# Mixture-of-experts kernel: the experts taken in an order sorted on chip by row count, 32-row parts for the small ones

## The chip, the cores and the metric

The kernel runs on one core of a Trainium2 chip. The metric is the device time of one launch in microseconds (us), as the median of several launches. A core has a matrix engine (PE, TensorE), with a weight-load side (PEld), a vector engine (DVE), a scalar engine (ACT), GpSimd (POOL), a queue engine that only issues transfers here (SP), and 16 DMA engines between HBM and the on-chip memory SBUF. PE writes to PSUM, 8 banks of 128 x 512 f32.

## The reference, cut to what matters

One layer: a mixer sub-layer (conditioned norm, stick-breaking attention, pooling, projections), then a top-4-of-32 expert sub-layer over 256 tokens of width 1024, all in float32:

```
logits = xt @ router_w + router_b            # 256 x 32
top_v, top_i = lax.top_k(logits, 4); gates = softmax(top_v)
...
gu = xb @ w_gu[e] + b_gu[e]                  # 1024 -> 2048, per expert
gate, up = jnp.split(gu, 2, axis=-1)
gate = jnp.minimum(gate, 7.0); up = jnp.clip(up, -7.0, 7.0)
act = (up + 1.0) * gate * jax.nn.sigmoid(1.702 * gate)
y = act @ w_dn[e] + b_dn[e]                  # 1024 -> 1024
...
x = x + gate2 * rmsnorm(sum over the 4 experts of gate * y)
```

Each expert has 8 MB of gate/up weights and 4 MB of down weights. How many tokens an expert gets is only known once the router has run. For the inputs timed here the reference's router gives, for experts 0 to 31, these row counts: 22 47 52 8 26 35 33 25 30 28 17 25 26 59 20 44 24 23 8 8 40 51 32 35 26 67 51 26 50 48 23 15. They sum to 1024. Expert 25 (67 rows) alone has more than 64.

## The kernel before, in words

The mixer runs first, and the router behind it. Then the experts run in index order, in **chunks** of 64 rows (`CAP`): an expert with more than 64 rows takes several chunks. There are 33 chunks here, since expert 25 takes two.

One chunk on PE is, in this order: `gate_up` (8 units of 1 MB of weights, each 4 matmuls of 64 stationary columns by 512; with the **scatter** of the chunk before, 4 matmuls, behind unit 4), `gather` of the next chunk's rows, `turn_pick`, `biases` (of the next chunk), `turn_act`, `turn_x`, and `down` (4 units of 1 MB, each 4 matmuls). A float32 matmul stands as two instructions in the trace. DVE clips and multiplies the hidden values (`activate`), adds the scattered rows to the sum (`accumulate`), and builds the one-hot tiles that gather and scatter rows (`picks`, `gated_picks`). ACT does the sigmoid and the copies out of PSUM.

Weights have 16 slots of 1 MB: 8 for gate/up, which every expert uses in turn, and 4 + 4 for down, for even and odd places (`parity`; for even ones two transfers of 2 MB). SP issues all weight transfers, in program order, and each waits until the last chunk that reads the slot's old contents is through with that unit (`gu_used`, `dn_used`). The first 16 units (gate/up of expert 0, down of experts 0 and 1) are issued during the mixer. From then on the order on SP is gu1, gu2, dn2, gu3, dn3, and so on (gu for gate/up, dn for down, 8 and 4 units).

Between the router and chunk 0 the row counts (`nchunk`) become on-chip tables: `base` (first chunk of each expert, chunks of each, last chunk before each), read into registers by PE, SP, ACT and DVE, and `chunk_e`, `chunk_c` (which expert and which part a chunk is), read by DVE. `keep_busy` gives PE matmuls whose results nobody reads.

Of the kernel before, what the change touches and what calls it, by code (L numbers as in the profile page):

```python
# [5 lines left out]
P = 128  # L6
# [3 lines left out]
BANK = 512  # L10
# [11 lines left out]
MAX_CHUNKS = EXPERTS + SEQ * TOP_K // CAP  # L22
# [6 lines left out]
for _name, _width in (("ident", P), ("ones", P), ("quad", 4), ("tri_neg", P), ("ones_neg", P),  # L29
                      ("band0", len(WINDOWS) * SEQ), ("band1", len(WINDOWS) * P), ("before", P),  # L30
                      ("slot", CHUNKS * P), ("expert", EXPERTS), ("row_of", EXPERTS + 1), ("before_e", EXPERTS + 1), ("passed", CHUNKS - 1),
                      ("chunk", LIST)):
    CONSTS[_name] = (_at, _at + _width)
    _at += _width
# [50 lines left out]
def build(nc, x, c, ada_w, ada_b, pre1_g, post1_g, pre2_g, post2_g, w_in, pool_w, pool_b, pool_scale,  # L85
# [8 lines left out]
    with ctx:  # L94
# [47 lines left out]
        nchunk = sb("nchunk", [EXPERTS, 4])  # L142

        over_by = sb("over_by", [EXPERTS, LIST])
        base = sb("base", [1, 3 * EXPERTS + 1], i32)
# [10 lines left out]
        def col(name, a=0, b=None):  # L156
# [6 lines left out]
        slot = k("slot").rearrange("p (c s) -> p c s", s=P)  # L163
# [33 lines left out]
        actT = area2[:, 3072:3584].rearrange("p (j s) -> p j s", s=P)  # L197
# [10 lines left out]
        GATE, UP, GATHER, DOWN, TURN, XTURN = range(6)  # L208
# [20 lines left out]
                 "mask_ready", "gate_ready", "rank_done", "count_done", "nchunk_ready", "base_done",  # L229
# [77 lines left out]
        def _(sp):  # L307
# [63 lines left out]
            def gate_up_after(e):  # L371

                last = sp.value_load(base[0:1, bass.ds(e + 2 * EXPERTS, 1)], min_val=0, max_val=MAX_CHUNKS)
# [4 lines left out]
            def down_after(e, parity):  # L378

                last = sp.value_load(base[0:1, bass.ds(e + (2 * EXPERTS - 1), 1)], min_val=0, max_val=MAX_CHUNKS)  # L380
# [22 lines left out]
        def _(pe):  # L403
# [271 lines left out]
            keep_busy(1, GATHER)  # L675
# [6 lines left out]
            for t in range(TT):  # L682
                last = mm(ps[0:EXPERTS, 4, 0:1], mask[:, t, :], ones[:, 0:1], start=(t == 0), stop=(t == 1))
            last.then_inc(s["count_done"], 1)
# [17 lines left out]
            outs = [(ps[CAP * h:CAP * h + CAP, bank, :], (2 * bank + h) * BANK)  # L702
                    for bank in (GATE, UP) for h in range(2)]

            def biases():

                for o, c0 in outs:
                    mm(o, esel, bgu_parts[:, c0:c0 + BANK], start=True, stop=False)
# [8 lines left out]
            def scatter(n, end=False):  # L717
# [3 lines left out]
                pe.wait_ge(m["acc_ready"], n + 1)  # L721
                for t in range(TT):
# [7 lines left out]
            def gate_up(g, e):  # L730

                for kk in range(GU_UNITS):
# [4 lines left out]
                    for o, c0 in outs:  # L737
                        last = mm(o, xg[:, kk % 4, (kk // 4) * CAP:(kk // 4 + 1) * CAP], slot_at(at)[:, c0:c0 + BANK],  # L738
                                  start=False, stop=(kk == GU_UNITS - 1))
# [4 lines left out]
            def turn_act(g):  # L744
# [3 lines left out]
                for i in range(4):  # L748
                    last = nc.tensor.transpose(ps[:, TURN, i * P:(i + 1) * P], act_sb[:, i * P:(i + 1) * P], ident)  # L749
                last.then_inc(m["turned"], 1)  # L750

            def down(g, e, parity):
# [3 lines left out]
                for u in range(DN_UNITS):  # L756
# [4 lines left out]
                    for r in range(2):  # L761
                        lhs = actT[:, 2 * rest + r, half * CAP:(half + 1) * CAP]
# [6 lines left out]
            def chunk(g, e, turn, parity):  # L769

                gate_up(g, e)
# [10 lines left out]
            gather(0)  # L782
            pe.wait_ge(bgu_rounded, 3)
            biases()
            pe.wait_ge(s["nchunk_ready"], 1)
            mm(ps[0:1, 5, 0:EXPERTS + 1], nchunk[:, 0:1], k("before_e")[0:EXPERTS, :], start=True, stop=True)
            mm(ps[0:1, 5, EXPERTS + 1:2 * EXPERTS + 1], nchunk[:, 0:1], ident[0:EXPERTS, 0:EXPERTS],
               start=True, stop=True).then_inc(s["base_done"], 1)
            mm(ps[0:EXPERTS, 4, 8:9], k("before_e")[0:EXPERTS, 1:EXPERTS + 1], nchunk[:, 0:1], start=True, stop=True)\
                .then_inc(s["ends_done"], 1)  # L790
            pe.wait_ge(s["base_ready"], 2)
            turn_x(0)
            pe.wait_ge(s["over_ready"], 1)
            mm(ps[0:1, GATHER, 0:LIST], ones[0:EXPERTS, 0:1], over_by[:, :], start=True, stop=True)
            mm(ps[0:1, GATHER, 128:128 + LIST], nchunk[:, 0:1], over_by[:, :], start=True, stop=True)\
                .then_inc(s["chunks_done"], 1)
            turn_pick(0)
            with pe.Fori(0, EXPERTS // ROUND) as rnd:
                for r in range(ROUND):
                    first = pe.value_load(base[0:1, bass.ds(rnd * ROUND + r, 1)], min_val=0, max_val=MAX_CHUNKS)  # L800
                    n = pe.value_load(base[0:1, bass.ds(rnd * ROUND + (r + EXPERTS + 1), 1)], min_val=1,
                                      max_val=CHUNKS)
                    with pe.Fori(0, n) as c:
                        chunk(first + c, rnd * ROUND + r, rnd, r)
# [6 lines left out]
        def _(act):  # L811
# [231 lines left out]
            with act.Fori(0, total) as g:  # L1043
# [5 lines left out]
                A(actT, ps[:, TURN, :].rearrange("p (j s) -> p j s", s=P), ACT.Copy).then_inc(m["actT_ready"], 1)  # L1049
# [519 lines left out]
```

## Time and profile before

| | us |
|---|---|
| median of 3 launches | 1189.07 (1187.97 to 1189.66) |
| the profiled execution, its time | 1191.83 |
| the profiled execution, its span | 1190.1 |
| PE busy in the span | 1093.8 |
| DVE busy | 403.9 |
| ACT busy | 194.8 |

The profile's times count from the span's start. Its groups of instructions carry the line of the code, the engine and the tiles written and read. The weight stream is the queue of SP. In the table of windows, "DMA" is the mean busy share of the 16 DMA engines, so that a share of 1 over a stretch says that the stream never paused. "PEclk" is the granted clock of PE: 1.00 is 2.4 GHz and 0.50 is 1.2 GHz.

### The profile page before, as it was taken

What the parts mean: (1) busy time and instruction counts of PE and PEld (TensorE: products, weight loads), DVE (VectorE), ACT (ScalarE), POOL (GpSimd) and SP (SyncE); (2) the same over time, 40 slices, a digit from 0 to 9 for tenths busy, and PEclk for the clock granted to TensorE, in tenths of its full rate; (3) what the DMA queues carried; (4) which work ended last, traced back from release to release, by engine and by line L of the source; (5) the groups of instructions that cost most, each with busy time, mean ns of one, the idle gap of its engine ahead of it and who ended that gap; (6) DMA issues with size and microseconds to landing.
All of it is one profiled execution on the core that took longest, in us unless ns stands there. A gap on an engine that the chain in (4) does not pass through costs nothing.

```text
span 1190.1 us, 14717 instructions
## 1 busy us (share of the span) xinstructions
PE 1093.8 (92%) x5125; PEld 444.9 (37%) x5126; DVE 403.9 (34%) x664; ACT 194.8 (16%) x311; POOL 10.1 (1%) x13
## 2 busy tenths in 40 slices
PE   4999979799999999999999999999999999999996
PEld 2877567333333333333333333333333333333332
DVE  0775594522232333222222222222222222222225
ACT  2674223300000111000000000000000000100002
POOL 0010000000000000000000000000000000000000
PEclk9999989899999999999999999999999999999999
DMA  9996493879999999999999999999999988999993
GB/s 367 389 332 257 156 355 139 346 302 425 422 424 422 424 422 424 422 424 422 424 422 424 421 425 422 425 422 424 422 424 422 424 373 328 420 425 421 425 421 133
DMA packets 66857, 455.84 MB, mean 383 GB/s; under 512 B 7638, under 2 KB 8634, under 8 KB 18682
## 3 DMA queue, kind: packets, MB, share of 16 engines
q1 hardware_dynamic: 64416, 453.14, 92.5%
q10 hardware_dynamic: 2426, 2.49, 0.7%
q8 instruction: 10, 0.16, 0.1%
q14 instruction: 5, 0.04, 0.0%
HBM read 454.56 MB, written 1.05 MB: 383 GB/s over the span
## 4 chain that ended last, share of the span: by engine, by line
PE 51%; DMA 28%; DVE 9%; SPq 5%; ACT 4%; issue 2%; ACTq 0%; DVEq 0%
DMA ring<-in_w_gu 27%; PE ps L738 24%; PE ps L764 11%; PE ps L724 3%; SPq L331 3%; SPq L337 2%; DVE area L1417 2%; PE ps L511 1%; PE ps L513 1%; PE ps L512 1%; DVE area L1414 1%; DVE area L1411 1%; PE ps L749 1%; ACT area L1045 1%; ACT area L1049 1%
## 5 line engine op out<-in xcount | busy, mean ns | idle before, releaser
L738 PE MATMUL ps<-ring,area 128*64 128x512 f32 x1848 | 422.4, 599 | 23.1 <-DMA ring<-in_w_gu 20.7
L1437 DVE TENSOR_TENSOR merged<-merged,ps 128x2048 f32<-128x2048 f32 x33 | 75.5, 2287 | 565.0 <-PE ps L724 565.0
L738 PEld LDWEIGHTS ps<-ring,area 128*64 128x64 f32 x1848 | 129.5, 137 | 305.8 <-issue 257.1
L764 PE MATMUL ps<-late,area 128*64 128x512 f32 x512 | 113.4, 595 | 5.2 <-ACT area L1049 5.2
L1045 ACT ACTIVATE area<-area 128x512 f32<-128x512 f32 x33 | 20.8, 630 | 564.4 <-DVE area L1411 564.4
L724 PE MATMUL ps<-ye,area 64*128 64x512 f32 x272 | 67.6, 615 | 0.7 <-ACT ye L1051 0.7
L764 PE MATMUL ps<-area 128*64 128x512 f32 x272 | 62.1, 598 | 5.6 <-ACT area L1049 5.6
L691 PE MATMUL ps<-x_sb,area 128*64 128x512 f32 x272 | 65.5, 603 | 0.9 <-DVE area L1391 0.9
L1148 DVE TENSOR_TENSOR w_lo<-ring,w_hi 128x1024 fp32r<-128x1024 f32 x42 | 52.1, 1251 | 35.4 <-ACT w_hi L904 35.3
L764 PEld LDWEIGHTS ps<-late,area 128*64 128x64 f32 x512 | 36.5, 137 | 71.8 <-issue 68.6
L738 PE MATMUL ps<-late,area 128*64 128x512 f32 x264 | 63.1, 598 | 0.0
L1051 ACT ACTIVATE ye<-ps 128x512 f32<-128x512 f32 x33 | 19.7, 597 | 239.7 <-PE ps L764 239.7
L904 ACT ACTIVATE w_hi<-ring 128x1024 fp32r<-128x1024 f32 x42 | 43.7, 1056 | 65.2 <-PE ps L513 20.8
L1411 DVE TENSOR_SCALAR area<-ps 128x512 f32<-128x512 f32 x33 | 22.8, 692 | 83.7 <-PE ps L738 83.7
L511 PE MATMUL ps<-w_hi,act_hi 128*128 128x512 f32 x96 | 38.7, 404 | 2.7 <-DVE w_lo L1148 2.7
L749 PE MATMUL ps<-const,area 128*128 128x128 f32 x132 | 21.7, 287 | 20.4 <-DVE area L1417 20.4
L724 PEld LDWEIGHTS ps<-ye,area 64*128 64x128 f32 x272 | 23.4, 186 | 44.4 <-issue 42.8
L513 PE MATMUL ps<-w_hi,act_lo 128*128 128x512 f32 x96 | 38.1, 397 | 0.0
L512 PE MATMUL ps<-w_lo,act_hi 128*128 128x512 f32 x96 | 38.0, 395 | 0.0
L1427 DVE TENSOR_TENSOR area<-ps,fac 128x256 f32<-128x256 f32 x68 | 28.6, 421 | 25.0 <-PE ps L714 25.0
L1417 DVE SCALAR_TENSOR_TENSOR area<-area 128x512 f32<-128x512 f32 x33 | 34.4, 1041 | 1.1
L691 PEld LDWEIGHTS ps<-x_sb,area 128*64 128x64 f32 x272 | 19.8, 138 | 39.4 <-issue 39.4
(218 smaller groups left out, 886.8 us busy)
## 6 DMA issues: line engine op xcount, KB each, us to landing
ring<-in_w_gu SPq DMA_DIRECT2D x224, 1024.0 KB, 24.4
late<-in_w_dn SPq DMA_DIRECT2D x32, 2048.0 KB, 27.6
late<-in_w_gu SPq DMA_DIRECT2D x32, 1024.0 KB, 25.5
area<-in_w_dn SPq DMA_DIRECT2D x32, 1024.0 KB, 25.8
ring<-in_ada_w SPq DMA_DIRECT2D x24, 1024.0 KB, 8.2
const<-in_w_dn SPq DMA_DIRECT2D x16, 1024.0 KB, 25.8
vu<-in_w_dn SPq DMA_DIRECT2D x16, 1024.0 KB, 26.8
ring<-in_w_in SPq DMA_DIRECT2D x14, 1024.0 KB, 10.3
```

Source lines behind the costliest of these rows:

```text
L331: sp.dma_start(slot_at(at), w_gu[0, e, j * P:(j + 1) * P, :]).then_inc(unit_in[at], 16)
L511: mm(o, act_hi[:, kk, at], whi[:, ws], start=(kk == 0), stop=False)
L512: mm(o, act_hi[:, kk, at], wlo[:, ws], start=False, stop=False)
L513: last = mm(o, act_lo[:, kk, at], whi[:, ws], start=False, stop=(kk == DB - 1))
L691: last = mm(ps[CAP * h:CAP * h + CAP, GATHER, :], pick[:, t, :], x_sb[:, t, h * BANK:(h + 1) * BANK], start=(t == 0), stop=(t == TT - 1))
L724: last = mm(ps[:, TURN + 2 * t + h, :], pickT[CAP * h:CAP * h + CAP, t * P:(t + 1) * P], ye[CAP * h:CAP * h + CAP, :], start=True, stop=True)
L738: last = mm(o, xg[:, kk % 4, (kk // 4) * CAP:(kk // 4 + 1) * CAP], slot_at(at)[:, c0:c0 + BANK], start=False, stop=(kk == GU_UNITS - 1))
L764: last = mm(ps[CAP * h:CAP * h + CAP, DOWN, :], lhs, slot_at(at)[:, r * D + h * BANK:r * D + (h + 1) * BANK], start=(u == 0 and r == 0), s ...
L904: A(w_hi[:, p % PAIRS, :], raw, ACT.Copy).then_inc(hi_ready, 1)
L1148: V.tensor_tensor(w_lo[:, p % PAIRS, :], part_of(p)[1], w_hi[:, p % PAIRS, :].bitcast(f32), ALU.subtract).then_inc(lo_ready, 1)
L1417: V.scalar_tensor_tensor(out=act_sb.rearrange("s (i p) -> s p i", i=4), in0=u_clip.rearrange("s (p i) -> s p i", i=4), scalar=1.0, in1=g_a ...
L1437: V.tensor_tensor(yacc[:, :, :], yacc[:, :, :], ps[:, TURN:8, :].rearrange("p (t h) n -> p t (h n)", t=TT), ALU.add)\
```

## The change

1. **Order.** The experts 0 and 1 keep the first two places. The other 30 are ranked by row count on chip (a comparison of all counts, and a 32 x 32 permutation `perm` applied by matmul). Places 2 and 3 take the two smallest. From place 4, even places take the 14 largest and odd places the rest in rising order. The even places rise over six, then take the four of most rows falling, so that the largest stands at place 16, and then the four between. With the counts above the places 0 to 31 have 22 47 | 8 8 | 30 8 32 15 33 17 35 20 35 23 40 23 67 24 59 25 52 25 51 26 44 26 48 26 50 26 51 28 rows.
2. **Parts.** Places 0, 1 and the even ones from 4 run chunks of 64 rows, each as two parts of 32 rows (`PART`). Places 2, 3 and the odd ones run chunks of 32 rows, with one part. The gate/up matmuls have 32 stationary columns, and four of them stand side by side in the array (`hidden(q, c)`: quarter q, part c). Each quarter takes its 512 columns out of a weight unit by a view with a stride (`both`): pairs of neighbours, each pair 4 elements from the next. There are still 33 chunks. `down`, `gather` and `scatter` are as before.
3. **Down weights first.** For places 2 and 3 SP issues the down weights ahead of the gate/up weights: gu1, dn2, gu2, dn3, gu3, gu4, dn4, and so on.
4. **First count.** PE reads the number of chunks of expert 0 from a tile of its own, `n_first`, before the tables are there, and the code of the first four places is written out. `base` is built later, and has a fourth part: the expert at each place.
5. `keep_busy` after the router gives 3 products instead of 1. The table of constants is wider: 1138 columns behind the bands in place of 790.

```diff
-            sp.wait_ge(s["base_ready"], 2)
-            gate_up_after(1)
-            with sp.Fori(1, EXPERTS // ROUND) as rnd:
+            sp.wait_ge(s["base_ready"], 3)
+            gate_up_after(1, 1)
...
+            for n in range(ROUND, 2 * ROUND):
+                e = expert_at(n)
+                down_after(n, e, n % ROUND)
+                gate_up_after(n, e)
+            with sp.Fori(2, EXPERTS // ROUND) as rnd:
                 for r in range(ROUND):
-                    gate_up_after(rnd * ROUND + r)
-                    down_after(rnd * ROUND + r, r)
+                    e = expert_at(rnd * ROUND + r)
+                    gate_up_after(rnd * ROUND + r, e)
+                    down_after(rnd * ROUND + r, e, r)
...
-            keep_busy(1, GATHER)
+            keep_busy(3, GATHER)
...
+            def both(w, q):
+
+                return w.rearrange("p (b h r i j) -> p b h i r j", b=2, h=2, i=2, j=2)[:, :, q // 2, q % 2]
+
+            def hidden(q, c):
+
+                return ps[PART * q:PART * q + PART, HIDDEN + c, :].rearrange("s (b r j) -> s b r j", b=2, j=2)
...
-                    for o, c0 in outs:
-                        last = mm(o, xg[:, kk % 4, (kk // 4) * CAP:(kk // 4 + 1) * CAP], slot_at(at)[:, c0:c0 + BANK],
-                                  start=False, stop=(kk == GU_UNITS - 1))
+                    for c in range(parts):
+                        rows_at = (kk // 4) * CAP + c * PART
+                        for q in range(4):
+                            last = mm(hidden(q, c), xg[:, kk % 4, rows_at:rows_at + PART], both(slot_at(at), q),
+                                      start=False, stop=(kk == GU_UNITS - 1), skip_group_check=True)
...
+            with pe.Fori(0, n_of_first) as c:
+                chunk(c, 0, 0, 0, PARTS_IN)
+            pe.wait_ge(s["base_ready"], 1)
+            expert(0, 1, PARTS_IN, CHUNKS)
+            for r in range(ROUND):
+                expert(1, r, 1, CHUNKS_SMALL)
+            with pe.Fori(2, EXPERTS // ROUND) as rnd:
+                expert(rnd, 0, PARTS_IN, CHUNKS)
+                expert(rnd, 1, 1, CHUNKS_SMALL)
...
+            dve.wait_ge(s["perm_done"], 1)
+            link(V.tensor_copy(by_place[:, :], ps[0:EXPERTS, 4, 0:4]))
...
+            put("rank_at", np.concatenate([held, small[:ROUND], np.stack([large, small[ROUND:]], axis=1).ravel(), [-1]])[None, :])
```

Where the change moves work, first PE between the gather of chunk 0 and its first gate/up matmul. Before (L714 is `turn_x`, L699 `turn_pick`, L800 and L801 read the tables):

```order
L789 MATMUL ps<-nchunk,const 32x1
L714 MATMUL ps<-const,area 128x128 [waits xt_ready,base_ready]
L714 MATMUL ps<-const,area 128x128 x3
L794 MATMUL ps<-over_by,const 1x49 [waits over_ready]
L795 MATMUL ps<-over_by,nchunk 1x49
L699 MATMUL ps<-const,area 128x128 [waits pickg_ready]
L699 MATMUL ps<-const,area 128x128
L798 UNCONDITIONAL_BRANCH
L798 ISA
L800 TENSOR_LOAD base
L801 TENSOR_LOAD base
L738 MATMUL ps<-ring,area 64x512 [waits unit_in4]
```

And now (L746 is `turn_x`, L725 `turn_pick`, L740 `biases`, L773 the gate/up matmul):

```order
L821 MATMUL ps<-per_e,perm 32x2 [waits perm_ready]
L826 TENSOR_LOAD n_first [waits first_ready]
L740 MATMUL ps<-bgu_round,area 32x512 [waits bgu_rounded]
L830 MATMUL ps<-nchunk,const 32x1 [waits nchunk_ready]
L746 MATMUL ps<-const,area 128x128 [waits xt_ready]
L746 MATMUL ps<-const,area 128x128 x3
L833 MATMUL ps<-const,nchunk 1x33
L836 MATMUL ps<-perm,const 1x32
L725 MATMUL ps<-const,area 128x128 [waits pickg_ready]
L840 MATMUL ps<-over_by,id_step 1x65 [waits over_ready]
L851 UNCONDITIONAL_BRANCH
L773 MATMUL ps<-ring,area 32x512 [waits unit_in4,xg_ready]
```

The two reads of `base` are gone from between `turn_pick` and the first gate/up matmul, the read of the first count stands ahead of the biases, and `turn_x` waits behind the sorted counts (`nchunk_ready`, then L830) in place of `base_ready`.

On DVE at the same place, what now stands between the picks of chunk 0 and the affine of its gathered rows (L1489); before, of these, only L1443 (as L1505), L1446 and L1447 (`base`), L1449 (as L1550) and the chain from L1454 (as L1521):

```order
L1505 TENSOR_SCALAR n_small,per_e<-const,ps 32x3 [waits count_done]
L1508 TENSOR_SCALAR n_small,by_count<-const,ps 32x7
L1510 TENSOR_SCALAR by_count<-ps 32x32
L1513 TENSOR_TENSOR per_e<-by_count,per_e 32x1 [waits per_e_ready]
L1515 TENSOR_SCALAR perm<-const,by_count 32x33 [waits per_e_ready]
L1517 CAST n_first<-per_e 1x1
L1521 TENSOR_REDUCE stat<-top_e 128x1 [waits exp_ready]
L1540 CAST by_place<-ps 32x4 [waits perm_done]
L1541 SCALAR_TENSOR_TENSOR nchunk<-by_place,const 32x1 [waits dve_step]
L1547 TENSOR_TENSOR chunk_step<-nchunk,const 32x1 [waits nchunk_ready]
L1550 TENSOR_SCALAR over_by<-const,ps 32x65 [waits ends_done]
L1489 TENSOR_TENSOR area<-ps,fac 128x4x64 [waits xt_turned]
```

The gate chain (L1521 on) now stands ahead of all that waits for PE, and the two `base` copies have moved behind the affine.

On SP, the end of gu1 and what follows it. Before:

```order
L331 DMA late<-in_w_gu 128x2048 [waits gu_used]
L392 UNCONDITIONAL_BRANCH
L373 TENSOR_LOAD base
L331 ISA [waits gu_used]
L331 DMA ring<-in_w_gu 128x2048
```

And now:

```order
L343 DMA late<-in_w_gu 128x2048 [waits gu_used]
L357 ISA [waits dn_used]
L357 DMA late<-in_w_dn 128x4096
L357 ISA [waits dn_used]
L357 DMA late<-in_w_dn 128x4096
L343 ISA [waits gu_used]
L343 DMA ring<-in_w_gu 128x2048
```

Behind gu1 stood the gate/up weights of place 2, waiting for chunk 1's units. Now the down weights of place 2 stand there, waiting for chunk 0's.

## Rows read from the trace of the kernel before

**Rows 1.** The page: busy time per engine, and the DMA rate in 40 slices.

```profile
PE 1093.8 (92%) x5125; PEld 444.9 (37%) x5126; DVE 403.9 (34%) x664; ACT 194.8 (16%) x311; POOL 10.1 (1%) x13
...
GB/s 367 389 332 257 156 355 139 346 302 425 422 424 422 424 422 424 422 424 422 424 422 424 421 425 422 425 422 424 422 424 422 424 373 328 420 425 421 425 421 133
```

**Rows 2.** Windows: length, busy per engine, PEclk, DMA share, GB/s.

```profile
256.00:258.00 2.00, 2.00 (x12) 0.74 (x10) 0.00 (x0) 0.00 (x0) 0.00 (x0) 1.00 0.20 82
...
256.00:266.00 10.00, 10.00 (x50) 3.51 (x48) 0.00 (x0) 0.60 (x1) 0.00 (x0) 1.00 0.24 84
978.00:992.00 14.00, 14.00 (x68) 4.76 (x64) 0.71 (x2) 0.60 (x1) 0.00 (x0) 1.00 0.33 108
...
300.00:940.00 640.00, 598.79 (x2782) 201.23 (x2778) 175.13 (x310) 59.30 (x110) 0.00 (x0) 1.00 1.01 423
```

**Rows 3.** Timeline of SP's queue: start, length, what it issued.

```profile
249.20 0.33 SPq L331 DMA_DIRECT2D late<-in_w_gu  x1
262.83 12.70 SPq L331 DMA_DIRECT2D ring<-in_w_gu  x7
```

**Rows 4.** Timeline of chunks 0 and 1 on PE.

```profile
230.78 11.16 PE L738 MATMUL ps<-ring,area 128*64 128x512 f32 x40 [1.52 <-DVE area L1430]
...
248.99 1.89 PE L691 MATMUL ps<-x_sb,area 128*64 128x512 f32 x8
...
253.85 7.09 PE L764 MATMUL ps<-late,area 128*64 128x512 f32 x32 [0.33 <-ACT area L1049]
...
260.76 8.76 PE L738 MATMUL ps<-ring,area 128*64 128x512 f32 x40
...
276.57 1.89 PE L691 MATMUL ps<-x_sb,area 128*64 128x512 f32 x8
```

**Rows 5.** Timeline of PE, the two chunks of expert 25.

```profile
963.38 1.94 PE L738 MATMUL ps<-ring,area 128*64 128x512 f32 x8 [0.64 <-DMA ring<-in_w_gu]
965.24 1.99 PE L724 MATMUL ps<-ye,area 64*128 64x512 f32 x8
967.16 3.65 PE L738 MATMUL ps<-ring,area 128*64 128x512 f32 x16
970.74 1.94 PE L738 MATMUL ps<-late,area 128*64 128x512 f32 x8
972.51 1.89 PE L691 MATMUL ps<-x_sb,area 128*64 128x512 f32 x8
...
984.28 8.76 PE L738 MATMUL ps<-ring,area 128*64 128x512 f32 x40
```

**Rows 6.** Timeline of PE, the last chunk and the last scatter.

```profile
1175.55 1.89 PE L764 MATMUL ps<-vu,area 128*64 128x512 f32 x8
1178.13 1.99 PE L724 MATMUL ps<-ye,area 64*128 64x512 f32 x8 [0.69 <-ACT ye L1051]
```

**Rows 7.** Window in which the weight stream ends.

```profile
1166.00:1168.00 2.00, 2.00 (x14) 0.56 (x10) 1.87 (x4) 1.20 (x3) 0.00 (x0) 1.00 0.60 250
```

**Rows 8.** Timeline from the picks of chunk 0 to its first matmul.

```profile
221.47 3.28 PE L691 MATMUL ps<-x_sb,area 128*64 128x512 f32 x8 [0.87 <-DVE area L1391]
...
226.14 0.66 PE L714 MATMUL ps<-const,area 128*128 128x128 f32 x4 [0.37 <-DVE base L1447]
226.17 0.20 DVE L1454 TENSOR_REDUCE stat<-top_e 128x1 f32<-128x4 f32 x2
...
228.35 0.23 DVE L1470 COPY area<-gate 128x64 f32<-128x64 f32 x2
...
229.74 0.42 DVE L1430 TENSOR_TENSOR area<-area,mod 128x256 f32<-128x256 f32 x1
```

**Rows 9.** Windows at the same place: PEclk is the third number from the end.

```profile
218.00:220.00 2.00, 0.47 (x4) 0.47 (x5) 1.64 (x8) 0.81 (x2) 0.00 (x0) 1.00 1.07 459
...
222.00:224.00 2.00, 2.00 (x8) 0.76 (x6) 0.00 (x0) 0.00 (x0) 0.00 (x0) 0.50 0.91 377
```

**Rows 10.** Groups by line in 16.1 to 21.2 us: matmuls with 32 stationary columns.

```profile
L437 PE MATMUL ps<-ring,cact 128*32 128x512 f32 x40 | 4.9, 644 | 0.0
```

More of the change, by code:

```diff
@@ L682, in _ @@
             for t in range(TT):
[L683 to L684 removed]
+                mm(ps[0:EXPERTS, 4, 0:2], mask[:, t, :], ones[:, 0:2], start=(t == 0), stop=False)
+            mm(ps[0:EXPERTS, 4, 0:2], k("tie")[0:1, :], k("expert")[0:1, 0:2], start=False, stop=True)
+            for t in range(TT):
+                mm(ps[0:EXPERTS, 4, 32:32 + EXPERTS], ones[:, 0:EXPERTS], mask[:, t, :], start=(t == 0), stop=False)
+            mm(ps[0:EXPERTS, 4, 32:32 + EXPERTS], ones[0:1, 0:EXPERTS], k("tie")[0:1, :], start=False, stop=True)\
+                .then_inc(s["count_done"], 1)
             def gather(g):
@@ L798, in _, with expert @@
[L798 to L804, printed above, removed]
+            def expert(rnd, r, parts, limit):
+                first = pe.value_load(base[0:1, bass.ds(rnd * ROUND + r, 1)], min_val=0, max_val=MAX_CHUNKS)
+                n = pe.value_load(base[0:1, bass.ds(rnd * ROUND + (r + EXPERTS + 1), 1)], min_val=1, max_val=limit)
+                with pe.Fori(0, n) as c:
+                    chunk(first + c, rnd * ROUND + r, rnd, r, parts)
@@ L1540, in constants @@
     put("band1", np.concatenate([b[P:SEQ, P:SEQ] for b in bands], axis=1))
-    put("slot", np.concatenate([CAP * n + 1 + np.arange(P) % CAP for n in range(CHUNKS)])[None, :])
+    within = np.arange(CAP)
+    put("slot", np.concatenate([np.where(within < PART, PART * n + 1 + within, -1) for n in range(CHUNKS_SMALL)]
+                               + [CAP * n + 1 + within for n in range(CHUNKS)])[None, :])
     put("passed", CAP * np.arange(1, CHUNKS)[None, :])
+    put("passed_small", PART * np.arange(1, CHUNKS_SMALL)[None, :])
+    held = np.arange(ROUND)
+    put("tie", np.concatenate([500.0 * held - 1000.0, -np.arange(ROUND, EXPERTS) / 64.0])[None, :])
+    n_large = (EXPERTS - 2 * ROUND) // 2
+    small, large = np.arange(ROUND, EXPERTS - n_large), np.arange(EXPERTS - n_large, EXPERTS)
+    large = np.concatenate([large[:n_large // 2 - 1], large[n_large // 2 + 3:][::-1], large[n_large // 2 - 1:n_large // 2 + 3]])
+    put("rank_at", np.concatenate([held, small[:ROUND], np.stack([large, small[ROUND:]], axis=1).ravel(), [-1]])[None, :])
+    put("own", row)
+    places = np.arange(EXPERTS + 1)
+    is_small = ((places >= ROUND) & ((places < 2 * ROUND) | (places % 2 == 1))).astype(np.float32)
+    is_small[EXPERTS] = 0
+    column = np.zeros((P, 1), np.float32)
+    column[0:EXPERTS, 0] = is_small[0:EXPERTS]
+    put("is_small", column)
+    column[0:EXPERTS, 0] = EXPERTS * (np.arange(EXPERTS) == EXPERTS - 1)
+    put("id_end", column)
+    column[0:EXPERTS, 0] = CHUNKS_SMALL * (is_small[1:] - is_small[:-1])
+    put("kind_step", column)
     put("expert", np.arange(EXPERTS)[None, :])
```

155 lines of the change are left out of this document (103 added, 52 removed).

## The prediction

> **What bounds the kernel now.** I read the page first, then the windows, then the timelines of the queue and of PE at the places where the windows show a pause. PE is busy 92% of the span [rows 1], which looks like the bound. But between 300 and 940 us the DMA share is 1.01 at 423 GB/s [rows 2]: the weight stream never pauses there, and a unit of 1 MB takes 1.0486 MB / 423 GB/s = 2.48 us, so an expert (12 units) 29.8 us. A chunk on PE takes less: from one first gate/up matmul to the gather 276.57 - 260.76 = 15.81 us, from the gather to the next first matmul 260.76 - 248.99 = 11.77 us, together 27.58 us [rows 4]. So the stream is the bound and PE hides behind it, and time is only to be had where the stream pauses, or behind its end. There are three such places.
>
> (a) Behind gu1. The DMA share is 0.20 in the first 2 us from 256 and 0.24 over 256 to 266 [rows 2]: a pause of 7.6 us, from 256.4 to 264.0. The queue issued the last unit of gu1 at 249.20 and the next one at 262.83 [rows 3]: gu2 waits until chunk 1, which starts at 260.76 [rows 4], is through with unit 0. A gate/up unit takes (15.81 - 1.92 for the scatter) / 8 = 1.74 us [rows 4, 5], so that is 262.5, and the stream is back 1.5 us behind the use.
>
> (b) At expert 25. Its first chunk frees no gate/up slot. Its second starts at 984.28 [rows 5], frees unit 0 at 986.0, and the stream is back at 987.5. The share over 978 to 992 is 0.33 [rows 2]: 9.4 us lost, so it had stopped at 978.1.
>
> (c) Behind the stream. It ends at 1166 + 0.60 x 2 = 1167.2 us [rows 7], but the last down matmul ends at about 1177.3 [rows 6], 10.1 us behind. PE had fallen behind by the extra chunk at (b) and makes up only 29.8 - 27.6 = 2.2 us per expert, over six experts. From there to the end (scatter, norm, output) nothing is changed.
>
> **The change part by part.** The stream carries the same 384 units, and the chunks stay 33: the rows at the small places are at most 28, and 67 still needs two. So the sum is: (a), (b), (c), and the start S of chunk 0, now 230.78 [rows 4].
>
> *The 32-column matmuls.* The trace has such a shape once, with the same 512 columns and four of them side by side: 40 instructions in 4.9 us [rows 10], or 0.98 us for a unit of 8. A small chunk then needs 0.98 us per unit in place of 1.74 (-6.1 us: 21.5 us), a large one, two parts, 1.96 (+1.8 us: 29.4 us). A large and a small one need 50.9 us of PE where the stream needs 59.6. So PE is ahead of the stream everywhere after the start, and in the middle this gains nothing. What those rows do not have is the stride: pairs of 8 bytes, 16 bytes apart. Lower bound: it costs nothing. Upper bound: half of what is fetched is thrown away, so double. I take nothing, since the elements streamed are the same number, and give the other end a rival.
>
> The Trainium skill, SBUF — State Buffer, "Door 1", has it that accesses within one 16-byte line run at full rate from two hits per line on, and that each crossing to a new line costs. Here every pair has its own line with exactly two hits, so that the page allows this stride and would punish the next wider one; no row of this trace shows it. By that page the sum stays as it is.
>
> *The start S.* Behind the picks of chunk 0 (done at about 221.3, since the gather that waits for them starts at 221.47 [rows 8]) DVE now does six short operations of some 0.20 us, as the row of L1454 has them, then the gate chain, which took 226.17 to 228.58 [rows 8], and which now need not wait for PE: it ends at about 222.7 + 2.4 = 225.1. Then four operations on the sorted counts with their waits, 1.1 us: 226.2. PE has long done the gather of chunk 0 (221.47 to 224.75 [rows 8]), the permutation and the biases. One small matmul, `turn_x` (0.66 us [rows 8]), the table matmuls, `turn_pick` and the list matmuls (together about 1.3 us by their neighbours) and 0.6 us for entering the loop give 229.1. Before, the affine ended at 230.16 [rows 8] and two reads of `base` lay between `turn_pick` and the loop; both reads are gone. So S moves from 230.8 to 229.1: -1.7 us. Bounds: -3 if the extra keep-busy products also spare the gather the half clock (PEclk 0.50 [rows 9]), which made it 3.28 us for matmuls that take 1.89 us later [rows 8, 4]; +2 if each of the dozen new hops between DVE and PE costs 0.3 us more than I took. The three products themselves lie in the wait for the mask.
>
> *(a) with the down weights first.* dn2 needs chunk 0's second down unit. Chunk 0's down begins 253.85 - 230.78 = 23.1 us behind S [rows 4], +1.8 for the large chunk, and two units of 7.09 / 4 take 3.5: S + 28.4, and with the 1.5 us from use to stream S + 29.9 = 259.0, where it was 264.0. From there on 360 units are left in either kernel, so all of it counts: **-5.0 us**. Is anything late next? gu2 follows 9.9 us later, at 268.9, and needs chunk 1's unit 0 (about S + 31.9 + 2.0 = 263.0): in time. dn3 comes at 288.8 and needs chunk 1's down (first unit about 285): in time. gu3 comes at 298.7, and chunk 2 began at about 291. gu4, straight behind gu3 at 318.5, needs chunk 3's unit 0: chunk 3 begins about 313, in time. This is what the two smallest experts are for; with large ones there, chunk 3 would begin about 321 and the stream would pause 4 us.
>
> *(b) at place 16.* The order does nothing for it: gate/up slots are single, and the next expert's still waits for the second chunk's unit 0. From the last unit's arrival to there lie the same steps. Three units and the scatter stand between the arrival of unit 4 (963.38) and the gather (972.51) [rows 5], so the large chunk's slower units show: 4 x 0.22 less what the wait for unit 7 hid, and unit 0 of the second chunk +0.2: **+1.0 us**, a pause of 10.4 us.
>
> *(c) the end.* The last place is small and PE is ahead, so its gate/up ends with its last unit. Unit 7 began at 970.74 [rows 5], 7.4 us before the stream stopped at 978.1; the gather then comes 7.4 - 0.98 = 6.4 us before the stream's end, down 4.9 us later (253.85 - 248.99 [rows 4]) and its end 6.9 us on: 5.4 us behind the stream in place of 10.1: **-4.7 us**. Against it stands the clock. In a small expert's gate/up PE works 0.98 of every 2.48 us, and ahead of 222 us a stretch with 0.47 us of matmuls in 2 was followed by a fall of the clock from 2.4 to 1.2 GHz, PEclk 0.50 [rows 9]. At the half clock the last gather and turns would cost about 2 us more. I take half: **+1.0**.
>
> The Trainium skill, TensorE: Matmul & The Clock Gate, "HAM oscillation", has the same thing: waits for weights between short bursts of matmuls throttle the clock again and again. By that rule the +1.0 would be +2.
>
> *Table of constants.* 348 columns more x 512 bytes = 178 KB, 0.4 us of a stream that is full in the first slices [rows 1]: **+0.3**.
>
> Sum: -5.0 + 1.0 - 4.7 + 1.0 + 0.3 = -7.4 us. The span goes from 1190.1 to 1182.7. The profiled execution took 1191.83, 2.8 above the median of the three launches, so I put the difference to the median: 1189.07 - 7.4 = **1181.7 us**.
>
> **The rivals.**
>
> *The stride slows the matmul (slower).* Place: every gate/up unit. A large and a small chunk hold 23.5 us of such matmuls and have 8.7 us to spare, so from a factor of 1.37 on PE becomes the bound. At 2 the pair takes 74.4 us for 59.6, +14.8 over 15 pairs: about 1400 us. For it: no row has a strided moving operand. Against: same element count, and half of every line is used. 8%. A small factor, 1.2, stays hidden in the middle (a large unit 2.35 us under 2.48) and costs chunk 0 3, place 16 1.5 us: about 1187.
>
> *The prologue grows and the clock stays low.* S at +2 in place of -1.7, and 2 us at the end: 1181.7 + 3.7 + 1 = 1186.4. For it: a dozen more dependent steps, and PE thinner than before. Against: the gate chain was idle-waiting for PE. With the case of factor 1.2, 12%.
>
> *More than I count.* The half clock also held chunk 0's first five units: 11.16 us for what takes 8.76 a chunk later [rows 4]. If keep-busy spared both, S and the restart come 3 to 4 us sooner: 1178. 8%.
>
> *The order hides the double chunk too*, as its placing might suggest: 10.4 us more, 1171. Nothing in the queue's waits allows it. 2%.
>
> **How the numbers follow.** The forecast has 70%, with 1179 to 1184.5 as its own range. To hold 8 in 10 I reach up to 1186.8 for the second rival and down to 1177.5 for the third; outside stay the slow stride, the hidden double and some tail. A measurement of this kernel tells about 0.2% (2.4 us) from no change, so slower than 1186.7 would be "same". Slower 8%, same 4%, faster 88%.
>
> **What would show it.** (1) The DMA share stays 1 from about 259 us to place 16, with a pause of 4 to 5 us before 259. (2) One pause of about 10 us in mid-span, near 16 experts x 29.8 us in, and none later. (3) A gate/up unit at about 2 us (large) and 1 us (small) where PE does not wait. (4) PE busy falls by some 60 us, and the time by only 7. (5) The last down ends 5 to 7 us behind the stream. (6) Chunk 0 starts at 229. A unit of 2 us in small chunks would prove the forecast wrong from the ground up; a start at 233 would take half of it.

## The result and the profile after

The changed kernel takes 1169.99 us as the median of four launches (1168.71 to 1170.59), the kernel before, beside it, 1189.37 (1187.97 to 1190.89). The ratio is 0.9834 with a 95% interval of [0.982, 0.9848]: 19.4 us less. The forecast was 1181.7, 7.4 us less, with a range down to 1177.5. The direction held and the size did not: the gain is 2.6 times the one forecast, and the time lies outside the range.

The profiled execution took 1170.00 us, its span is 1168.3, 21.8 less than the one shown of before. The page's rows that answer to [rows 1]:

```profile
PE 1029.2 (88%) x6369; PEld 383.8 (33%) x6370; DVE 406.5 (35%) x676; ACT 194.9 (17%) x311; POOL 10.1 (1%) x13
...
GB/s 372 389 335 273 167 357 134 402 405 424 421 424 422 425 425 424 425 423 425 424 425 424 424 349 352 427 422 427 422 427 421 426 422 428 421 425 424 424 424 206
```

PE is busy 64.6 us less, the span is 21.8 us shorter, and the stream now shows one dip, in mid-span. The windows at the start, in the middle, at the pause and at the stream's end (length, busy per engine, PEclk, DMA share, GB/s):

```profile
228.00:238.00 10.00, 10.00 (x84) 2.84 (x80) 2.83 (x4) 0.00 (x0) 0.00 (x0) 1.00 1.02 426
...
250.00:252.00 2.00, 2.00 (x12) 0.44 (x12) 0.00 (x0) 0.28 (x1) 0.00 (x0) 1.00 0.77 291
...
340.00:640.00 300.00, 263.87 (x1684) 76.91 (x1678) 84.42 (x150) 29.06 (x54) 0.00 (x0) 0.97 1.01 424
...
694.00:706.00 12.00, 11.67 (x77) 3.78 (x78) 1.60 (x4) 1.19 (x2) 0.00 (x0) 1.00 0.20 70
...
1150.00:1152.00 2.00, 2.00 (x12) 0.62 (x10) 0.00 (x0) 0.00 (x0) 0.00 (x0) 1.00 0.38 160
```

The pause of 7.6 us behind gu1 [rows 2] has shrunk to 0.5. The pause at the expert with 67 rows is 9.6 us (9.4 before). The stream ends at 1150.8 in place of 1167.2 [rows 7]. The first row shows something the forecast did not speak of: between 228 and 238 us the stream is full. In the kernel before it was not:

```profile
228.00:238.00 10.00, 7.85 (x26) 2.52 (x28) 2.73 (x12) 0.38 (x1) 0.00 (x0) 0.66 0.70 277
```

All 16 slots were filled by about 232 us, and chunk 0 had freed none. Now it has, before the stream runs dry. So the stream paused at a fourth place, for 3.0 us, beside the three of the forecast. That pause cost nothing of its own, since the return behind gu1 waited for chunk 1 all the same [rows 3, 4]. The queue (start, length, what was issued) and PE on chunks 0 and 1, which answer to [rows 3] and [rows 4]:

```profile
239.99 0.33 SPq L343 DMA_DIRECT2D late<-in_w_gu  x1
248.43 3.77 SPq L357 DMA_DIRECT2D late<-in_w_dn  x2
253.81 13.20 SPq L343 DMA_DIRECT2D ring<-in_w_gu  x7
```

```profile
217.93 1.94 PE L717 MATMUL ps<-x_sb,area 128*64 128x512 f32 x8 [0.30 <-DVE area L1448]
...
223.25 9.21 PE L773 MATMUL ps<-ring,area 128*32 128x512 f32 x80
...
239.85 1.94 PE L717 MATMUL ps<-x_sb,area 128*64 128x512 f32 x8
...
244.58 7.09 PE L801 MATMUL ps<-late,area 128*64 128x512 f32 x32 [0.25 <-ACT area L1104]
...
251.60 9.22 PE L773 MATMUL ps<-ring,area 128*32 128x512 f32 x80
...
279.96 4.71 PE L773 MATMUL ps<-ring,area 128*32 128x512 f32 x40
284.60 1.99 PE L757 MATMUL ps<-ye,area 64*128 64x512 f32 x8
```

dn2 goes out at 248.43, behind chunk 0's second down unit, and the stream hardly stops. Chunk 0 starts at 223.25 in place of 230.78, its first gather takes 1.94 us in place of 3.28 [rows 8], and its first five units take 9.2 us in place of 11.16 [rows 4] although each is now slower at the same clock. A large unit takes 1.83 us (five from 251.60 to the scatter at 260.75), and a small one 0.93 (five from 279.96 to 284.60). The end, which answers to [rows 6]:

```profile
1142.69 1.10 PE L773 MATMUL ps<-late,area 128*32 128x512 f32 x8 [1.37 <-DMA late<-in_w_gu]
1143.72 1.94 PE L717 MATMUL ps<-x_sb,area 128*64 128x512 f32 x8
...
1153.73 1.89 PE L801 MATMUL ps<-vu,area 128*64 128x512 f32 x8
1156.32 1.99 PE L757 MATMUL ps<-ye,area 64*128 64x512 f32 x8 [0.69 <-ACT ye L1108]
```

The last gate/up unit waits for its weights, so PE is not behind, and the last down ends at 1155.6, 4.9 us behind the stream, where it was 10.2 by the same rows (1177.4 against 1167.2).

Added up between the two profiled executions, each term from one row to the next:

| stretch | before | after | difference | forecast |
|---|---|---|---|---|
| span start to the first mask matmul | 219.53 | 216.00 | -3.5 | +0.3 |
| from there to chunk 0 (S) | 11.25 | 7.25 | -4.0 | -1.7 |
| chunk 0 to its down | 23.07 | 21.33 | -1.7 | +1.8 |
| its down to the stream's return | 10.15 | about 5.9 | -4.2 | -5.1 |
| the pause at 67 rows | 9.4 | 9.6 | +0.2 | +1.0 |
| the rest of the stream, 360 units | | | about -3 | 0 |
| stream's end to the last down's end | 10.2 | 4.9 | -5.4 | -3.7 |

### The profile page after: what moved, and what is told of

The parts are those of the page before. It is cut to its first block, busy times and chain, and to the rows that moved or that the text cites. A ratio compares the mean times of both kernels' runs of the same rounds, so it can differ in the third digit from the quotient of the medians.

```text
span 1168.3 us, 17336 instructions
## 1 busy us (share of the span) xinstructions
PE 1029.2 (88%) x6369; PEld 383.8 (33%) x6370; DVE 406.5 (35%) x676; ACT 194.9 (17%) x311; POOL 10.1 (1%) x13
## 4 chain that ended last, share of the span: by engine, by line
DMA 42%; PE 36%; SPq 8%; DVE 7%; ACT 3%; issue 3%; ACTq 0%; DVEq 0%
DMA ring<-in_w_gu 37%; PE ps L773 16%; PE ps L801 7%; SPq L343 5%; DMA late<-in_w_gu 4%; SPq L349 3%; PE ps L757 3%; PE ps L533 1%; PE ps L535 1%; PE ps L534 1%; DVE area L1479 1%; DVE hT L1233 1%; DVE w_lo L1205 1%; PE ps L615 1%; DMA ring<-in_ada_w 1%
## 5 line engine op out<-in xcount | busy, mean ns | idle before, releaser
L773 PE MATMUL ps<-ring,area 128*32 128x512 f32 x2800 | 354.7, 632 | 63.4 <-DMA ring<-in_w_gu 63.4
L773 PEld LDWEIGHTS ps<-ring,area 128*32 128x32 f32 x2800 | 76.5, 109 | 325.5 <-issue 203.0
L801 PE MATMUL ps<-late,area 128*64 128x512 f32 x544 | 120.5, 595 | 5.4 <-ACT area L1104 5.4
L757 PE MATMUL ps<-ye,area 64*128 64x512 f32 x272 | 75.2, 675 | 0.7 <-ACT ye L1108 0.7
L801 PEld LDWEIGHTS ps<-late,area 128*64 128x64 f32 x544 | 38.7, 137 | 76.2 <-issue 71.9
L801 PE MATMUL ps<-area 128*64 128x512 f32 x256 | 58.5, 598 | 5.2 <-ACT area L1104 5.2
L773 PE MATMUL ps<-late,area 128*32 128x512 f32 x400 | 51.5, 615 | 10.4 <-DMA late<-in_w_gu 10.4
L757 PEld LDWEIGHTS ps<-ye,area 64*128 64x128 f32 x272 | 26.3, 209 | 55.7 <-issue 54.1
L1489 DVE TENSOR_TENSOR area<-ps,fac 128x256 f32<-128x256 f32 x68 | 28.5, 420 | 25.4 <-PE ps L746 25.4
L717 PEld LDWEIGHTS ps<-x_sb,area 128*64 128x64 f32 x272 | 16.6, 136 | 49.6 <-issue 40.1
## 6 DMA issues: line engine op xcount, KB each, us to landing
ring<-in_w_in SPq DMA_DIRECT2D x14, 1024.0 KB, 10.4
```

What stands on the lines that cost most here:

```text
L717: last = mm(ps[CAP * h:CAP * h + CAP, GATHER, :], pick[:, t, :], x_sb[:, t, h * BANK:(h + 1) * BANK], start=(t == 0), stop=(t == TT - 1))
L757: last = mm(ps[:, TURN + 2 * t + h, :], pickT[CAP * h:CAP * h + CAP, t * P:(t + 1) * P], ye[CAP * h:CAP * h + CAP, :], start=True, stop=True)
L773: last = mm(hidden(q, c), xg[:, kk % 4, rows_at:rows_at + PART], both(slot_at(at), q), start=False, stop=(kk == GU_UNITS - 1), skip_group_ ...
L801: last = mm(ps[CAP * h:CAP * h + CAP, DOWN, :], lhs, slot_at(at)[:, r * D + h * BANK:r * D + (h + 1) * BANK], start=(u == 0 and r == 0), s ...
```

## The experiments

All were compared with the kernel before on the same chip. Where a time is set against the changed kernel's 1169.99, the two medians come from different comparisons. "Mask to chunk 0" is the time from the first mask matmul (L678 before, L700 after) to the first gate/up matmul.

**More keep-busy products alone**, in the kernel before.

```diff
-            keep_busy(1, GATHER)
+            keep_busy(3, GATHER)
```

> The kernel before, with 3 keep-busy products behind the router in place of 1. Theory A (the clock): the two more products fill PE's thin stretch ahead of the first gather, so that the gather of chunk 0 takes 1.9 us in place of 3.3 and chunk 0 begins at full clock, its first five gate/up units 8.8 us in place of 11.2: from the first mask matmul to chunk 0's down about 30.5 us in place of 34.3, and 1185.5 us. Theory B (the rewritten tables): the clock has nothing to do with these products, the path is as before, 1189.

1186.16 us against 1189.69, ratio 0.9978 [0.9965, 0.9992], 3.5 us less. PE from the mask on:

```profile
215.60 0.41 PE L678 MATMUL ps<-mask,const 128*128 128x32 f32 x2
...
217.53 1.94 PE L691 MATMUL ps<-x_sb,area 128*64 128x512 f32 x8 [0.86 <-DVE area L1391]
...
225.16 7.33 PE L738 MATMUL ps<-ring,area 128*64 128x512 f32 x24 [1.46 <-DVE area L1430]
```

Theory A is half right. The gather is at full clock (1.94 us against 3.28), and mask to chunk 0 is 9.56 us in place of 11.25. But chunk 0 still began at half clock: its first three units took 7.33 us where 5.2 would do.

**Fewer keep-busy products**, in the changed kernel: the same line turned back to 1.

> The changed kernel with 1 keep-busy product as before. Theory A: the half clock returns at the first gather or at chunk 0 and costs 1.4 to 4 us, so 1171.5 to 1174. Theory B: no effect, 1170. In both cases the first mask matmul shows whether the stage ahead of the router, which is 3.5 us earlier in the changed kernel's trace (216.0 against 219.5), depends on anything behind it; it should not.

1172.36 us, ratio 0.9858 [0.9825, 0.9891], 2.4 us above the changed kernel's 1169.99. The two intervals overlap, so it is the trace that shows the effect.

```profile
216.88 0.63 PE L700 MATMUL ps<-mask,const 128*128 128x32 f32 x2 [1.62 <-DVE mask L1431]
...
219.44 3.68 PE L717 MATMUL ps<-x_sb,area 128*64 128x512 f32 x8
...
226.00 9.23 PE L773 MATMUL ps<-ring,area 128*32 128x512 f32 x80
```

The gather is back at half clock, 3.68 us, and mask to chunk 0 is 9.12 in place of 7.25: the products are worth 1.9 us here and 1.7 in the kernel before, each from one pair of traces. What is left between 11.25 and 9.12, 2.1 us (or 2.3, between 9.56 and 7.25 with the products), goes with the rewritten path: the gate chain ahead of the waits, and the first count read early. The path was not moved by itself. Chunk 0 itself is at full clock without the products (five units in 9.2 us). That part I had tied to the products, and it does not follow from them.

**Down weights first alone**, in the kernel before.

```diff
-            with sp.Fori(1, EXPERTS // ROUND) as rnd:
+            for n in range(ROUND, 2 * ROUND):
+                down_after(n, n % ROUND)
+                gate_up_after(n)
+            with sp.Fori(2, EXPERTS // ROUND) as rnd:
```

> The kernel before with the down weights of places 2 and 3 issued ahead of their gate/up weights, and nothing else. Theory A: the stream comes back 1.5 us behind chunk 0's second down unit (about 258.8) in place of 264.0, and with large chunks at places 2 and 3 one small pause of about 0.7 us follows ahead of the gate/up weights of place 4: 1189.4 - 4.5 = 1184.9. Rival: the pause moves whole to the next gate/up transfer, 1189.

1185.81 us, ratio 0.9969 [0.9951, 0.9986], 3.9 us less. The pause and the place ahead of the gate/up weights of place 4:

```profile
252.00:256.00 4.00, 4.00 (x22) 1.34 (x19) 0.73 (x2) 0.00 (x0) 0.00 (x0) 1.00 0.39 164
314.00:322.00 8.00, 8.00 (x40) 2.54 (x36) 0.00 (x0) 0.25 (x1) 0.00 (x0) 1.00 0.94 346
```

The pause is 2.4 us in place of 7.6, and 0.5 us comes back later (0.06 of 8 us). As expected; the interval of the ratio leaves 1.7 to 5.8 us.

**Down weights last**, in the changed kernel: the two lines of `for n in range(ROUND, 2 * ROUND)` on SP in the other order.

> The changed kernel with the gate/up weights of places 2 and 3 ahead of their down weights, as before. Theory A: the stream waits for chunk 1's unit 0 (251.6 + 1.8 + 1.5 = 254.9 in place of 250.5): +4.4 us, 1174.4. Rival: since the stream is far ahead by then it costs nothing, 1170.

1177.4 us, ratio 0.9901 [0.987, 0.9932], 7.4 us more than the changed kernel's 1169.99. The expected +4.4 was too little.

```profile
250.00:258.00 8.00, 8.00 (x60) 2.30 (x60) 0.00 (x0) 0.60 (x1) 0.00 (x0) 1.00 0.27 85
```

The pause is 5.8 us in place of 0.5, +5.3. The first mask matmul came at 217.57 in this trace, 1.6 us later than in the other, which is most of the rest between these two executions; what makes up the rest in the medians is not shown. So this order is worth 4 to 5 us in either kernel, and needs nothing of the 32-row parts to do most of it.

**The wider table alone**: 348 unused columns in the kernel before.

```diff
-                      ("chunk", LIST)):
+                      ("chunk", LIST), ("pad", 348)):
```

> The kernel before with 348 unused columns more in the table of constants, which gives it the width of the changed kernel's. It tells where the 3.5 us ahead of the router come from. Theory C: the wider table shifts the mixer's first transfers by some 0.4 us, and with them where PE's clock falls, so that the first mask matmul comes at about 216 in place of 219.5 and the time is about 1186. Rival D: the table costs its 0.4 us and no more, 1189.8, and the 3.5 us come from elsewhere.

1186.72 us against 1189.53, ratio 0.9979 [0.9968, 0.999]: faster, where I had put +0.3. Mask to chunk 0 (11.28 us) and the pause (7.6 us) are those of before. The first mask matmul came at 215.59, so both numbers of theory C came out, but its cause did not: the kernel before comes to 215.44 without the wider table (below). What differs is the stretch between the two pauses:

```profile
260.00:972.00 712.00, 668.99 (x3112) 225.92 (x3110) 197.31 (x350) 66.79 (x124) 0.00 (x0) 1.00 1.01 424
```

Between the return behind gu1 and the stop at expert 25 lie 288 units. They took 712.7 us here and 714.4, 714.9 and 714.6 in the traces of before, of the first experiment and of before again (below): 1.7 to 2.2 us less. In the trace of down weights first alone, which has the narrow table too, they took 715.8 without its late pause of 0.5. Over all 360 units behind gu1 it is 890.9 us here against 893.8, 894.3 and 893.7. So the effect is in the stream's rate. These traces come from different chips, but it is no difference of chips alone: on the chip of the first experiment (894.3), the trace of down weights last, with the wide table, has 891.8. The wider table moves every tile behind it in SBUF; whether that is the cause was not tried.

**The largest expert last**, in the changed kernel.

```diff
+    large = np.concatenate([large[large != EXPERTS - 1], [EXPERTS - 1]])
     put("rank_at", np.concatenate([held, small[:ROUND], np.stack([large, small[ROUND:]], axis=1).ravel(), [-1]])[None, :])
```

> The changed kernel with the expert of 67 rows at place 30 (the last even place) in place of 16. Theory A: the pause of the stream stays about 9.6 us wherever it stands, but PE has no time to make up the second chunk, and the last down matmul ends some 17 us behind the stream in place of 4.7: about 1182. Rival: the place does not matter, 1170.

1182.54 us, ratio 0.9937 [0.9918, 0.9956], 12.5 us more. The stream ended at 1151.8. PE:

```profile
1118.28 9.21 PE L773 MATMUL ps<-ring,area 128*32 128x512 f32 x80
...
1155.08 1.08 PE L773 MATMUL ps<-late,area 128*32 128x512 f32 x8
1156.27 1.94 PE L717 MATMUL ps<-x_sb,area 128*64 128x512 f32 x8
...
1166.12 1.89 PE L801 MATMUL ps<-vu,area 128*64 128x512 f32 x8
```

The last gate/up unit does not wait for its weights, and the last down ends 16.2 us behind the stream. The pause of the stream was 8.9 us. So the place does nothing for the pause, and all for the end, as expected.

**Every place as a large one**, order kept: all places run two parts and chunks of 64 rows, and `is_small` is zero.

> The changed kernel with every place run as a large one (two parts, chunks of 64 rows), the order kept. Theory A: PE is hidden (28.4 us a chunk under 29.7), so the halved work of the small chunks is worth only what it gives at the start (a pause of about 1.6 us ahead of the gate/up weights of place 4) and at the end (0.9 us): 1172.5. Rival: the small chunks carry the gain, over 1176.

1177.15 us, ratio 0.9894 [0.9871, 0.9917], 7.2 us more than the changed kernel's 1169.99. Theory A missed the size by 4.7 us. The rival's number, over 1176, came out, but not its account: the small chunks carry 7 us or less of the 19.4. The windows behind gu1, ahead of the gate/up weights of place 4, and at place 16:

```profile
248.00:250.00 2.00, 2.00 (x12) 0.72 (x10) 0.00 (x0) 0.00 (x0) 0.00 (x0) 1.00 0.23 94
310.00:314.00 4.00, 4.00 (x40) 1.11 (x36) 0.00 (x0) 0.00 (x0) 0.00 (x0) 1.00 0.55 178
698.00:712.00 14.00, 13.15 (x92) 4.59 (x88) 2.82 (x7) 1.51 (x4) 0.00 (x0) 1.00 0.21 77
```

Pauses of 1.5, 1.8 and 11.0 us (0.5, 0 and 9.6 before the edit) and some small ones, 15.3 in all against 10.1, and the last down 5.6 us behind the stream against 4.9: +5.9 of the 7.2. In part this is chance: chunk 0, whose code is the same, took 22.87 us to its down in place of 21.33, with PEclk below 1 between 222 and 226, and so the first of the pauses. Small chunks are therefore worth about 5 to 7 us, at the pauses and at the end, and nothing in the stretches between, where the stream is full at 424 GB/s in both kernels (340 to 640 us).

**The stride.** Two kernels change only the view of a weight unit. First, columns one by one, 4 apart, and then 512 side by side. The number of matmuls and of columns is the same in both, but the hidden columns land in another order.

```diff
-                return w.rearrange("p (b h r i j) -> p b h i r j", b=2, h=2, i=2, j=2)[:, :, q // 2, q % 2]
+                return w.rearrange("p (b r i j) -> p b i r j", b=2, i=4, j=1)[:, :, q]      # step 4
+                return w.rearrange("p (q b r j) -> p q b r j", q=4, b=2, j=2)[:, q]         # plain
```

> The changed kernel with each quarter's columns taken one by one, 4 elements apart (no two neighbours share a 16-byte line); the hidden columns come out in another order, so the result of the experts is not the reference's. Theory A (a line must be used at least twice): a large unit takes about twice its 1.83 us, PE is the bound, 1300 to 1420 us. Rival (any stride is free): 1.83 us and 1170.

> The changed kernel with each quarter's 512 columns taken side by side, without a stride; the hidden columns come out in another order, so the result of the experts is not the reference's. Theory A (a stride that uses each 16-byte line twice is free): a large unit 1.83 us as with the stride, 1170. Rival (the pairs cost a little): 1.72 to 1.78 us a unit, and up to 1 us less.

1423.38 us, ratio 1.1962 [1.1934, 1.1991], and 1170.73, ratio 0.9844 [0.9826, 0.9862]. The first five units of chunk 0, step 4 and then plain:

```profile
224.20 18.29 PE L773 MATMUL ps<-ring,area 128*32 128x512 f32 x80
242.41 1.99 PE L757 MATMUL ps<-ye,area 64*128 64x512 f32 x8
```

```profile
224.29 8.79 PE L773 MATMUL ps<-ring,area 128*32 128x512 f32 x80
233.01 1.99 PE L757 MATMUL ps<-ye,area 64*128 64x512 f32 x8
```

From the start to the scatter: 18.21, 8.72, and in the changed kernel 251.60 to 260.75, 9.15 us. A large unit takes 3.64 us with single elements, 1.83 with pairs and 1.74 without a stride. So the pairs cost 5% over no stride, where the prediction took nothing and the Trainium skill, SBUF — State Buffer, "Door 1", has full rate from two hits in a 16-byte line on. The 5% are 0.7 us a chunk, hidden nearly everywhere. Single elements, one in each 16 bytes, cost a factor of 2.1 over no stride, a penalty as that section has it. PE then becomes the bound, as the prediction's rival had it (about 1400).

**The two kernels again**, unchanged, the second also beside the last experiment.

> The kernel before, unchanged, for another profile of it. Theory D (the stage ahead of the router varies from one execution to the next with the moments at which PE's clock falls in it): the first mask matmul comes at 215 to 219.5 us, not at 219.5 again, while the 11.3 us from there to chunk 0 stay, and the stream's rate lies between 421 and 425 GB/s. Rival: 219.5 again, so that the 3.5 us belong to the change.

> The changed kernel, unchanged, for another profile and beside the next one on the same chip. 1170; first mask matmul at 215 to 218, 7.25 us from there to chunk 0, a pause of 9.6 us at place 16 and 4.7 us from the stream's end to the last down's.

Before: 1189.22 us, in a single launch. After: 1170.48 (1166.33 to 1174.11, five runs), ratio 0.9849 [0.9832, 0.9865]. The first mask matmul and the gather, before:

```profile
215.44 0.50 PE L678 MATMUL ps<-mask,const 128*128 128x32 f32 x2 [1.61 <-DVE mask L1374]
...
217.88 3.68 PE L691 MATMUL ps<-x_sb,area 128*64 128x512 f32 x8 [0.78 <-DVE area L1391]
```

It came at 215.44 here, at 212.73 in the changed kernel again, and between 215.24 and 217.69 in the nine experiments told so far, of either kernel. So 219.53 in the trace that I had worked from is the latest of all, and the -3.5 us belong to the execution, not to the change. Its execution took 1191.83, 2.8 above its median. Where PE's clock falls in the mixer is not the same from trace to trace: PEclk was 0.91 over 80 to 100 us and 0.86 over 200 to 212 in the trace of before, and 1.00 over both in before again. That goes with the later point; how much of the 4.1 us it makes was not measured. After again has its first mask matmul 3.3 us earlier than the first trace of the changed kernel, outside the 215 to 218 expected, and its execution took 1166.33 us, 3.7 less. It has mask to chunk 0 of 7.25, chunk 0 to its down of 21.34, a pause of 9.3 us, and 4.1 us from the stream's end to the last down's. Before again has 12.28 to chunk 0, where 11.3 was expected: with one product that stretch varies by 1.0 us between the traces of the same kernel, so the split between products and path above is good to about 1 us. The seven other traces of the changed kernel with three products have 7.23 to 7.29.

**Down weights first behind the largest expert too**: SP's loop is cut at place 16, and for places 17 and 18 `down_after` stands ahead of `gate_up_after`.

```diff
+            rounds(2, 8)
+            for n in range(16, 20):
+                e = expert_at(n)
+                if n in (17, 18):
+                    down_after(n, e, n % ROUND)
+                    gate_up_after(n, e)
+                else:
+                    gate_up_after(n, e)
+                    down_after(n, e, n % ROUND)
+            rounds(10, EXPERTS // ROUND)
```

> The changed kernel with the down weights ahead of the gate/up weights at places 17 and 18 too. Theory A: the pause at place 16 is one of gate/up slots alone, and the down slots of place 15 are long free, so dn17 (9.9 us) fills it whole; then dn18 must wait for the second down unit of place 16's second chunk, some 2.7 us, and nothing behind it: about 7 us less than the changed kernel, 1163. Rival: PE, which the second chunk put behind, only moves the pause on, and the time is 1168 to 1170.

1164.68 us (1162.63 to 1164.94), ratio to before 0.9792 [0.9779, 0.9806], beside 0.9849 [0.9832, 0.9865] of the changed kernel on the same chip: 5.8 us less, the fastest version here.

```profile
690.00:724.00 34.00, 32.30 (x224) 10.60 (x222) 11.99 (x23) 4.48 (x9) 0.00 (x0) 1.00 1.00 417
724.00:730.00 6.00, 6.00 (x34) 1.92 (x34) 0.00 (x0) 0.58 (x1) 0.00 (x0) 1.00 0.67 232
730.00:1140.00 410.00, 366.11 (x2357) 106.50 (x2350) 117.33 (x206) 39.26 (x74) 0.00 (x0) 0.97 1.01 424
```

```profile
674.86 1.92 SPq L349 DMA_DIRECT2D vu<-in_w_dn  x1
702.87 13.41 SPq L343 DMA_DIRECT2D ring<-in_w_gu  x7
717.75 0.33 SPq L343 DMA_DIRECT2D late<-in_w_gu  x1
726.13 3.75 SPq L357 DMA_DIRECT2D late<-in_w_dn  x2
```

dn17 was in the queue by 674.86, and the stream is full through the whole second chunk. The one pause is 2.0 us (0.33 of 6), behind gu17, and none follows. Theory A, 1 us high in the gain.

## Why the prediction was right and wrong

**What bounds the kernel: right.** The stream does. PE lost 64.6 us of work, and the stream was full in the middle in both kernels (DMA share 1.01), at 423 GB/s before [rows 2] and 424 now. The 3 us that it got shorter go with this rate, not with PE's work.

**(a) down weights first: right**, in mechanism and nearly in size: -4.2 us in the traces against -5.1, and 3.9 and 5.3 us by the two experiments that move only this. The small experts at places 2 and 3 do keep the pause ahead of place 4 away; with large ones it was 1.8 us, not the 4 that I gave (and my own steps, 321 + 2.0 + 1.5 against 318.5, add to 6).

**(b) the pause at 67 rows: right in mechanism, its +1.0 too much.** 9.6 us, where 10.4 was forecast and 9.4 was before. That the order hides it was given 2%, and it does not. The large unit takes 1.83 us, not 1.96, which is part of it.

**(c) the end: right in mechanism**, -5.4 in place of -3.7. The +1.0 for the half clock did not come, nor the +2 that the prediction takes from the Trainium skill, TensorE: Matmul & The Clock Gate, "HAM oscillation": PEclk was 1.00 in every window from 1138 to 1156. In the changed kernel again it did fall inside the last gate/up, to 0.50 from 1130 to 1136, and was back at 1.00 before the last gather. It fell inside small chunks in mid-span too, where the stream hides it (0.97 over 730 to 1140 in the last experiment's row).

**The start: the step that failed.** S was forecast at 229.1 and came at 223.25, and chunk 0 behind it was mis-sized too.

(1) The path to S gave -4.0 us, not -1.7. DVE behind the picks of chunk 0, which end at 217.8 in this trace:

```profile
217.71 0.20 DVE L1505 TENSOR_SCALAR_CACHE_REDUCE n_small<-const,ps 32x3 f32<-32x3 f32 x1
...
218.49 0.20 DVE L1521 TENSOR_REDUCE stat<-top_e 128x1 f32<-128x4 f32 x2
...
220.69 0.23 DVE L1537 COPY area<-gate 128x64 f32<-128x64 f32 x2
...
221.27 0.14 DVE L1547 TENSOR_TENSOR chunk_step<-nchunk,const 32x1 f32<-32x1 f32 x1
```

The forecast had 7.8 us from the picks to S (221.3 to 229.1), and it took 5.5. The gate chain took the 2.4 that I gave it. The six short operations ahead of it took 0.7, not 1.4; the sorted counts ended 0.5 behind it, not 1.1; and from there to S it was 1.8, not 2.9, of which 0.3 is a slip in my adding (the steps come to 228.8). The gather is not on this path: at 1.94 us it ended at 219.87, before the gate chain's end at 220.9. With one product, at 3.68 us, it is: there DVE waited 0.9 us for the matmuls behind it (L1540). So the full clock, which I named only as a bound of -3, is worth 1.7 to 1.9 us by the two experiments, and in my sum the gather was held to be done in time at either clock.

(2) The stage ahead of the router was 3.5 us earlier, where the sum had nothing but the table's +0.3. This belongs to the execution and not to the change. I took one trace's 219.5 as the kernel's.

(3) What follows S, chunk 0 up to its down, was forecast 1.8 us longer and came 1.7 us shorter: it ran at full clock. That was in the rival "More than I count", with 8% and 1178. Its effect came about, but not by its cause, the keep-busy products, since chunk 0 is at full clock with one product too. Why chunk 0 begins at full clock is not settled. It did in the changed kernel with 3 products and with 1, where the gather's end lies 3.4 and 2.9 us ahead of it; it did not in the first experiment, where 5.7 us lie between, nor wholly in the kernel with large places only, where it is 3.4 us again.

In medians the forecast missed by 12.0 us. From the table, as an estimate: 2.3 are the path to S, 3.5 chunk 0, 3 the stream's rate, 1.7 the end, 0.8 the pause at 67 rows, less 0.9 for (a). The stage ahead of the router gives 3.8 between the traces, but 2.8 of them is what the profiled execution of before lay above its median. That makes 11.4, and 0.6 is not placed.

**The table of constants: wrong in sign.** +0.3 was forecast, and the width alone measured -2.8 us (0.1 to 0.3%), in the stream's rate. The changed kernel's stream was faster as well, 890.7 us over 360 units, where the wide table alone has 890.9. That these are the same thing is argued from the rates, not shown.

**The range** took in each of these for itself and not together. The profiled execution was already 2.8 us above its median, which should have warned me that its stretches were not the kernel's.

## What to carry to other kernels

When a transfer stream is the bound, count the places where it pauses and ask of each which slot it waits for; if another kind of slot is free by then, issue that transfer first. That was worth 4 to 5 us at the start and 5.8 at the largest expert, with a few lines each, while 64.6 us less matrix work gave nothing in the middle. Down weights first, two more products and the wider table, each alone in the kernel before, gave 3.9, 3.5 and 2.8 us, and none of them needs the sorted order or the 32-row parts; that they add up was not run. Before a stretch of one trace is taken as the base of a sum, see how far its own execution lies from the median, since two traces of the same kernel had the same stage end 4.1 us apart.

## What the runs showed that I had not expected

- A matmul whose moving operand uses one 4-byte element of each 16-byte line takes 3.64 us for a unit, one with a pair in each 1.83, and one without a stride 1.74.
- With two keep-busy products more behind the router, the first gather took 1.94 us in every trace, where it had taken 3.28 to 3.68.
- 348 unused columns in a table, 1392 bytes per partition, made the stream of 288 units 1.7 to 2.2 us shorter, where the three traces without them and with the same order of transfers lie within 0.5 us.
